# Four FFN weight units loaded ahead of the memory attention's, one read-out moved in FFN, and the output scaled by two engines

## The diff under test

The first four FFN units are loaded behind the groups `mk0`, `mk1`, `upa1` and `mk2`; before, the first two stood behind `mv0` and the next two behind the last use of an extra slot. To make room, the second pair of `w2a` slots now holds units 2 and 3, and the `w2b` slots, which share memory with the extra slots, hold units 4 and 5. ScalarE and VectorE round and split these units where they did. For chunk 4 of FFN the transposes of chunk 3 (the fourth) are read out between units 22 and 23, before they were read behind both; unit 23 is the second down unit. At the end the product with the gain is formed on VectorE ahead of the norm's factor, and the two halves are scaled by it on VectorE and on ScalarE; before, VectorE formed both halves with one operation each.

```diff
--- before.py
+++ after.py
@@ -233,7 +233,7 @@
 
 
 
-LOADS_FIRST2 = (G_MV[0], G_MV[0], EXTRA_LAST_GROUP + 1, EXTRA_LAST_GROUP + 1)
+LOADS_FIRST2 = (G_MK[0], G_MK[1], G_UPA[1], G_MK[2])
 SLOTS_FIRST2 = (G_MV[1], G_H2T[1], N_RING1_GROUPS, N_RING1_GROUPS)
 SPLITS2 = {}
 for _v, _s in enumerate(SLOTS_FIRST2):
@@ -398,14 +398,12 @@
         def unit2(v):
 
             b = v % SLOTS2
-            if EARLY2 <= b < EARLY2 + EXTRA2:
-                b -= EARLY2
-                return w2b_raw[:, b, 0, :], w2b[:, b, 0, :], w2b[:, b, 1, :]
-            if b >= EARLY2:
-                b -= EXTRA2
             if b < EARLY2 + LATE2:
                 return w2a_raw[:, b, 0, :], w2a[:, b, 0, :], w2a[:, b, 1, :]
             b -= EARLY2 + LATE2
+            if b < EXTRA2:
+                return w2b_raw[:, b, 0, :], w2b[:, b, 0, :], w2b[:, b, 1, :]
+            b -= EXTRA2
             return w2c_raw[:, b, :], w2c_lo[:, b, :], w2c_hi[:, b, :]
         (_, u_hi, u_lo, silu, hid) = phase(
             pad("pad_u", 96), ("u_hi", [P, KT, P], F32R), ("u_lo", [P, KT, P], F32R), ("silu", [P, 2, HALF], F32),
@@ -448,6 +446,7 @@
             sem("ml_full"), sem("mmax"), sem("mprob"), sem("minv"), sem("mt_full"), sem("mt_act"), sem("mt_dve"),
             sem("mav_full"), sem("om_ready"))
         swap_set, sum_ready = sem("swap_set"), sem("sum_ready")
+        gained, first_out = sem("gained"), sem("first_out")
         down_full, h3_ready, out_ready, out_done = sem("down_full"), sem("h3_ready"), sem("out_ready"), sem("out_done")
         act_step, dve_step = sem("act_step"), sem("dve_step")
 
@@ -514,13 +513,12 @@
                 if v < EARLY2:
 
                     sp.wait_ge(group_full, G_GATE[-1] + 1)
-                elif v < EARLY2 + EXTRA2:
+                elif v < EARLY2 + LATE2:
+
+                    sp.wait_ge(av_full, N_PAIRS)
+                elif v < EARLY2 + LATE2 + EXTRA2:
 
                     sp.wait_ge(group_full, EXTRA_LAST_GROUP + 1)
-                elif v < EARLY2 + EXTRA2 + LATE2:
-
-                    sp.wait_ge(av_full, N_PAIRS)
-                    sp.wait_ge(group_full, G_MV[-1] + 1)
                 elif v < SLOTS2:
 
                     sp.wait_ge(group_full, G_OM[-1] + 1)
@@ -587,8 +585,8 @@
                 what(n)
             for v in range(SPLIT_FIRST2, N_UNITS2):
                 load2(v)
-            for c in range(2):
-                sp.wait_ge(out_ready, c + 1)
+            for c, ready in enumerate((first_out, out_ready)):
+                sp.wait_ge(ready, 1)
                 sp.dma_start(out[:, blk(c, HALF)], hg[:, blk(c, HALF)]).then_inc(out_done, 16)
             sp.wait_ge(out_done, 32)
 
@@ -1233,10 +1231,13 @@
                 for v in AHEAD[c][0]:
                     round_w2(v)
                 gate(c)
-                for v in AHEAD[c][1]:
+                early = c == len(FF_CHUNKS) - 2
+                for v in AHEAD[c][1][:1 if early else 2]:
                     round_w2(v)
                 if c:
                     round_turned(G_FF[("hidt", c - 1)])
+                for v in AHEAD[c][1][1 if early else 2:]:
+                    round_w2(v)
             round_turned(G_LAST_HIDT)
             for v in AHEAD[-1]:
                 round_w2(v)
@@ -1247,6 +1248,9 @@
                                accum_out=norm[:, 2, 2 + c:3 + c]).then_inc(sq_ready, 1)
             act.wait_ge(sum_ready, 1)
             inverse_rms(2, 0.0)
+            act.wait_ge(r_ready, 3)
+            act.wait_ge(gained, 2)
+            act.activation(hg[:, HALF:D], hg[:, HALF:D], ACT.Copy, scale=norm[:, 2, 1:2]).then_inc(out_ready, 1)
 
         @block.vector
         def _(dve):
@@ -1591,10 +1595,13 @@
                 for v in AHEAD[c][0]:
                     rest2(v)
                 hidden(c)
-                for v in AHEAD[c][1]:
+                early = c == len(FF_CHUNKS) - 2
+                for v in AHEAD[c][1][:1 if early else 2]:
                     rest2(v)
                 if c:
                     rest_turned(G_FF[("hidt", c - 1)])
+                for v in AHEAD[c][1][1 if early else 2:]:
+                    rest2(v)
             rest_turned(G_LAST_HIDT)
             for v in AHEAD[-1]:
                 rest2(v)
@@ -1606,13 +1613,12 @@
                 dve.tensor_tensor(h[:, at], h[:, at], ps[:, 3 + c, :], ALU.add).then_inc(h3_ready, 1)
             dve.wait_ge(row_in[2], 16)
             dve.wait_ge(h3_ready, 2)
+            dve.tensor_tensor(hg[:, 0:HALF], h[:, 0:HALF], gain_r[:, 2, 0:HALF], ALU.mult).then_inc(gained, 1)
             dve.wait_ge(sq_ready, 2)
             dve.tensor_scalar(norm[:, 2, 0:1], norm[:, 2, 2:3], norm[:, 2, 3:4], EPS, ALU.add, ALU.add).then_inc(sum_ready, 1)
+            dve.tensor_tensor(hg[:, HALF:D], h[:, HALF:D], gain_r[:, 2, HALF:D], ALU.mult).then_inc(gained, 1)
             dve.wait_ge(r_ready, 3)
-            for c in range(2):
-                at = blk(c, HALF)
-                dve.scalar_tensor_tensor(hg[:, at], h[:, at], norm[:, 2, 1:2], gain_r[:, 2, at], ALU.mult, ALU.mult
-                                         ).then_inc(out_ready, 1)
+            dve.tensor_scalar(hg[:, 0:HALF], hg[:, 0:HALF], norm[:, 2, 1:2], None, ALU.mult).then_inc(first_out, 1)
 
 
 def tiles(w, cols):
```

## What the kernel has to compute

```python
n = rmsnorm(h)
qa, ka, va, qb, kb, vb, gate_a, gate_b = split(n @ w_in)
o_a = dilated_attention(qa, ka, va)          # 8 heads
o_b = stick_breaking(qb, kb, vb)             # 8 heads
h = h + (sigmoid(gate_a) * (o_a @ w_up_a) + sigmoid(gate_b) * (o_b @ w_up_b)) @ w_out
h = h + memory_attention(rmsnorm(h), rmsnorm(mem)) @ w_o_mem   # 4 heads
n = rmsnorm(h)
h = h + (silu(n @ w_ffn_gate) * (n @ w_ffn_up)) @ w_ffn_down
out = rmsnorm(h)
```

## Where the time went without the edit

| | before |
|---|---|
| median of 3 runs | 445.11 us (444.05 to 445.84) |
| the profiled execution | 446.06 us |
| span of its slowest core | 444.3 us (cores from 438.4 to 444.3) |
| TensorE matmul busy | 403.4 us, 91% |
| VectorE busy | 315.8 us, 71% |
| ScalarE busy | 257.8 us, 58% |
| moved by DMA | 82.02 MB, mean 185 GB/s |

### Profiler output for the unedited kernel

The page is one execution under the profiler, slowest core; times in us unless marked ns, Lnnn a source line. Parts: engine busy times, 40 slices in busy tenths (PEclk is TensorE's granted clock), DMA queues, the critical chain, the costliest instruction groups (busy, mean ns, idle before and its releaser), DMA issues.

```text
span 444.3 us, 5402 instructions; the slowest of 8 cores (438.4 to 444.3 us)
## 1 busy us (share of the span) xinstructions
PE 403.4 (91%) x2136; PEld 333.3 (75%) x2136; DVE 315.8 (71%) x352; ACT 257.8 (58%) x292; POOL 0.2 (0%) x4
## 2 busy tenths in 40 slices
PE   1999999999998999999997587999987999997993
PEld 1887888788886888889876366878865788886882
DVE  1997434567495663958977968969754999888772
ACT  3962557183453723634656478749626976766751
POOL 0000000000000000000000000000000000000000
PEclk9999999999999999999998899999999999998998
DMA  6980066061021020172378187799979999999921
GB/s 175 313 254 10 12 193 222 20 218 53 1 62 43 0 58 1 50 236 58 97 251 277 47 320 212 233 292 325 307 241 302 319 334 339 343 344 342 344 89 48
DMA packets 18777, 82.02 MB, mean 185 GB/s; under 512 B 2464, under 2 KB 2720, under 8 KB 14400
## 3 DMA queue, kind: packets, MB, share of 16 engines
q1 hardware_dynamic: 18752, 81.68, 57.6%
HBM read 80.68 MB, written 0.52 MB: 183 GB/s over the span
## 4 chain that ended last, share of the span: by engine, by line
PE 67%; DMA 13%; DVE 9%; ACT 6%; issue 3%; SPq 0%; DVEq 0%; ACTq 0%
PE ps L635 18%; PE ps L617 17%; PE ps L898 8%; PE ps L762 8%; PE ps L941 7%; DMA w2a_raw<-weights_in 7%; DMA w_raw<-weights_in 5%; PE ps L709 3%; PE ps L670 2%; PE ps L693 2%; DVE w_lo L1268 2%; DMA x_f<-x_t_in 2%; PE ps L717 1%; DVE e L1396 1%; DVE w2a L1273 1%
## 5 line engine op out<-in xcount | busy, mean ns | idle before, releaser
L1268 DVE TENSOR_TENSOR w_lo<-w_raw,w_hi 128x1024 fp32r<-128x1024 f32 x60 | 71.7, 1220 | 28.6 <-ACT w_hi L987 28.2
L987 ACT ACTIVATE w_hi<-w_raw 128x1024 fp32r<-128x1024 f32 x60 | 62.2, 1054 | 29.9 <-DMA w_raw<-weights_in 29.9
L1273 DVE TENSOR_TENSOR w2a<-w2a_raw,w2a 128x2048 fp32r<-128x2048 f32 x16 | 36.4, 2286 | 6.2 <-ACT w2a L992 6.2
L635 PE MATMUL ps<-w_hi,n_hi 128*128 128x512 f32 x112 | 36.7, 409 | 0.0
L635 PE MATMUL ps<-w_hi,n_lo 128*128 128x512 f32 x112 | 35.2, 396 | 0.0
L635 PE MATMUL ps<-w_lo,n_hi 128*128 128x512 f32 x112 | 35.1, 395 | 0.0
L992 ACT ACTIVATE w2a<-w2a_raw 128x2048 fp32r<-128x2048 f32 x16 | 30.4, 1912 | 7.6 <-DMA w2a_raw<-weights_in 7.5
L693 PE MATMUL ps<-ident,z 128*128 128x128 f32 x112 | 17.6, 295 | 13.2 <-DVE p_t L1419 7.0
L617 PE MATMUL ps<-n_hi,w_hi 128*128 128x512 f32 (+1 forms) x128 | 29.5, 372 | 0.0
L617 PE MATMUL ps<-n_lo,w_hi 128*128 128x512 f32 (+1 forms) x128 | 28.3, 362 | 0.0
L617 PE MATMUL ps<-n_hi,w_lo 128*128 128x512 f32 (+1 forms) x128 | 28.2, 362 | 0.0
(11 more groups left out here) (237 smaller groups left out, 786.2 us busy)
## 6 DMA issues: line engine op xcount, KB each, us to landing
w_raw<-weights_in SPq DMA_DIRECT2D x60, 512.0 KB, 5.8
w2a_raw<-weights_in SPq DMA_DIRECT2D x16, 1024.0 KB, 15.9
w2c_raw<-weights_in SPq DMA_DIRECT2D x9, 1024.0 KB, 15.8
w2b_raw<-weights_in SPq DMA_DIRECT2D x8, 1024.0 KB, 15.6
wx_raw<-weights_in SPq DMA_DIRECT2D x11, 512.0 KB, 7.8
x_f<-x_t_in SPq DMA_DIRECT2D x7, 512.0 KB, 11.6
gain_r<-gain_rows_in SPq DMA_DIRECT2D x3, 512.0 KB, 9.0
mem_f<-mem_t_in SPq DMA_DIRECT2D x1, 1024.0 KB, 8.6
```

What stands on the lines that cost most here:

```text
L635: ins = pe.matmul(to, a(j * per_unit + m), w[:, blk(m, HALF)], start=(j == 0 and n == 0 and m == 0), stop=(u == units[-1] and n == 2 and m ...
L987: act.activation(hi, raw, ACT.Copy).then_inc(w_rounded, 1)
L1268: dve.tensor_tensor(lo, raw, hi.bitcast(F32), ALU.subtract).then_inc(w_rest, 1)
L1273: dve.tensor_tensor(lo, raw, hi.bitcast(F32), ALU.subtract).then_inc(w2_rest, 1)
```

## Measured

The kernel now needs 1.0% more time.

Against the kernel before, the changed kernel takes 1.0103 times as long, 95% interval 1.0064 to 1.0143. That is +4.6 us on 445.11 us, so 449.7 us. Both ends of the interval lie above 1, so the slowdown is clear, though it is smaller than the 2% from which a kernel is called slower here. Four of the seven executions of the changed kernel (461.6 to 475.6 us) ran with some cores at a lower granted clock and are left out of the ratio; the profiled one is among them, with 0.91 on the cores 2 and 3 and 0.96 to 0.98 on the six others, so core 4 is shown here for both kernels, and means are over the six.

The account below looks back on a forecast made before the run. TensorE was taken to bound the kernel, with transfers deciding where it pauses. Terms: 6 - 1.2 - 2.5 - 0.7 = +1.6, less 0.4 for other cores, giving 446.3 us, range 442.0 to 450.0.

Parts of the forecast that it names:

- the first residual transposes slip by about 4 us, the second by up to 7, and TensorE stalls 6 us: Ahead of the query projection: FFN units queued before key and query units delay both transposes, costing TensorE 6 us.
- the first two units nearly fit, with 1 us of spill: Loads up to 285 us: two 1 MB FFN units go where DMA engines are 0.53 busy, spilling 1 us.
- 1.2 us come back between 315 and 335 us: TensorE idles 1.5 us from 325 to 335; ScalarE's 11.8 us wait for an FFN unit goes, returning 1.2 us.
- the 2.8 us before the third FFN unit stay: In FFN: this 2.8 us wait stays, as the unit's rounding stands behind the square sum and a table load.
- the 2.5 us for the transposed hidden values go: In FFN: TensorE's 2.5 us wait vanishes through the new order and the two units' lead.
- the shared scaling saves 0.7 us: At the end: the second output transfer waits for two 0.75 us scalings in a row; sharing them saves 0.7 us.
- 0.4 us off, as other cores need not be as tight: Allowance on the summed slowdown: cores other than the profiled one may be less tight, taking off 0.4 us.
- A rival that fell in part: the clock: Key group, rival set for the extra matmuls: the halved clock costs; 2.8 us kept, 446.5 to 447.5 us; no chance given.

## Review

### Why the prediction was right in direction and had some of its terms wrong

**The main cause.** The kernel is slower because the third and the fourth FFN weight unit, 1 MB each, were queued ahead of the last memory key unit and of the query units at a time when the DMA engines were already fully busy. With these two sent later, and everything else of the change kept, the ratio to the kernel before is 0.9985 (0.9948 to 1.0021); with them it is 1.0103 (1.0064 to 1.0143). On one core the key unit took 15.3 us from issue to landing instead of 9.2, and TensorE reached the second residual transposes 6.8 us later in the mean of the cores. The rest of the change gave back less: 1.6 us in FFN and 1.3 us at the end.

**Forecast: the first residual transposes slip by about 4 us, the second by up to 7, and TensorE stalls 6 us.** Right in mechanism, the stall a little small. Means over cores: +4.3 us at the first, +6.8 us at the second (15.7 to 22.5 us from the last mixer transposes). The order of the queue and each engine's fixed program order explain it: on one core the key unit was rounded 6.1 us later and the second query unit 9.7 us later.

**Forecast: the first two units nearly fit, with 1 us of spill.** Too small for the arrivals. With only these two early, the key unit on one core was rounded 3.1 us later than before. TensorE paid about 1 us (mean 16.7 us up to the second residual transposes, beside 15.7), because that unit had been in hand ahead of its use. That the forecast had this cost about right is luck: it left out both the larger delay and the time in hand, and they cancelled.

**Forecast: 1.2 us come back between 315 and 335 us, as ScalarE no longer waits for an FFN unit.** This step failed, at the reading of a row. The 11.8 us were the transfer's time from issue to landing; ScalarE was idle for it for 0.4 us, and TensorE did not wait for that unit. TensorE idles 1.0 us from 325 to 335 us in both kernels on the same core, in waits of 0.2 to 0.4 us that belong to the memory attention's own chain of transposes, softmax and read-outs. Nothing came back: the stretch from the second residual transposes to those for FFN went from 29.2 to 30.0 us in the mean, and without one core, whose granted clock fell to 0.66 there, it is 29.3.

**Forecast: the 2.8 us before the third FFN unit stay.** Right: 2.8 and 2.9 us. ScalarE forms the square sum, loads a table (1.28 us) and rounds the unit at once behind it, without a wait for data.

**Forecast: the 2.5 us for the transposed hidden values go.** Right for the core that was read and too large for the chip: of eight cores, three had no such wait and the mean was 1.0 us. On the two cores of the kernel before whose clock fell right behind this wait (to 0.72 and 0.80 in a window of 5 us) the next transposes came 1.5 us later than elsewhere; with this the way from the fourth to the last hidden transposes gave back 1.6 us in the mean. With the new load order alone two cores had no wait and 6.2 us up to the fifth transposes, as in the changed kernel, so the two units' lead is likely enough. What the moved read-out adds by itself was not shown.

**Forecast: the shared scaling saves 0.7 us.** Too small: the mean from the last hidden transposes to the end fell by 1.3 us (32.15 to 30.83). The terms are in these lines of core 4, before and after: the norm's factor and the scalings, and the times of the two output transfers from issue to landing.

```profile
436.04 0.20 ACT L1137 ACTIVATE norm<-norm 128x1 f32<-128x1 f32 x1
436.28 1.41 DVE L1614 SCALAR_TENSOR_TENSOR hg<-h,norm,gain_r 128x512 f32<-128x512 f32 x2 [0.51 <-ACT norm L1137]
```

```profile
DMA to landing us min/median/max: 2.1/2.6/3.1
```

```profile
439.70 0.20 ACT L1135 ACTIVATE norm<-norm 128x1 f32<-128x1 f32 x1
439.94 0.48 DVE L1621 TENSOR_SCALAR hg<-hg,norm 128x512 f32<-128x512 f32 x1
440.12 0.72 ACT L1253 ACTIVATE hg<-hg,norm 128x512 f32<-128x512 f32 x1 [0.22 <-DVE hg L1619]
```

```profile
DMA to landing us min/median/max: 2.0/2.2/2.3
```

From the end of the factor to the end of the second scaling it took 1.45 us before (436.24 to 437.69) and 0.94 after (439.90 to 440.84): 0.5 us. The slower of the two output transfers landed 3.1 us after its issue before and 2.3 after: 0.8 us, which the forecast had not counted. What shortened it was not tested. So the larger part of the gain at the end was not foreseen.

**Forecast: 0.4 us off, as other cores need not be as tight.** Not borne out. Before, the profiled core took 16.2 us from the last mixer transposes to the second residual transposes and the mean was 15.7, so the others did have more time in hand; but every core at full clock needed 20.9 us or more afterwards, so nowhere was it enough for the delay.

**The sum.** Forecast 6 - 1.2 - 2.5 - 0.7 - 0.4 = +1.2 us; measured in the mean of cores 6.8 + 0.8 - 1.6 - 1.3 = +4.7 us, and +4.6 us in time (1.0103). The range to 450.0 held it by 0.3 us. The value of 446.3 was 3.4 us short: the largest part (2.0) is the 1.2 us that never came back together with the 0.8 in their place, 0.7 of these from the one core whose clock fell; then FFN (0.9), the stall (0.8) and the allowance for other cores (0.4), less 0.6 at the end.

**A rival that fell in part: the clock.** Behind the new wait TensorE's granted clock read 0.80 and 0.86 in two windows of 10 us, and the first pass of the key group took 2.05 us instead of 1.19, as at the lower of its two levels, 1.2 GHz. From the first to the second residual transposes that core took 6.5 us instead of 3.3, 0.5 of it a wait, which looks like 2.7 us lost to the clock. With 30 extra matmuls put in front of the wait the clock stayed at 1.00 in the key group, and the second residual transposes came no earlier (22.6 us after the last mixer transposes in the mean, beside 22.5), as they waited for the query units; the ratio was 1.0104. In that kernel the clock fell further on instead, on seven of eight cores, so it does not show what the clock costs in the stretch behind.

### What to carry to other kernels

Before a load is moved up in a shared queue, list what stands behind it at that moment and when each of these units is used; only bytes that fit into idle time of the queue are free, and here the first two of four units nearly were. A transfer in the chain that ended last has its time from issue to landing beside it, and this is not the wait of the engine that uses it: here 11.8 us and 0.4 us. A gain from such a wait has to be traced to an idle time of the bottleneck; where there is none, nothing comes back. Look at all cores before pricing a wait: the slowest core showed 2.5 us where the mean was 1.0.

### What the runs showed of the hardware

- TensorE's clock fell behind a wait of 3.7 us on core 4 (0.80 and 0.86 in two windows of 10 us), and in the key group this did not delay the next transposes, whose operand came later still. Where no such wait followed it did cost: in the kernel before, on the two cores whose clock fell behind the wait for hidden values, 7.4 and 7.6 us instead of 5.9 up to the next transposes. The Trainium skill, "TensorE: Matmul & The Clock Gate", Part 1, has the throttled state as the default, released by activity; the trace agrees (on core 4, 0.80 and 0.86 behind the wait, 1.00 with extra matmuls in its place).
- Transfers issued into one queue landed in their order when the DMA engines were full: 1 MB, 512 KB, 1 MB and twice 512 KB, issued from 282.14 to 288.7 us, landed at 297.0, 298.4, 301.7, 303.2 and 304.9 us. The Trainium skill, "DMA: Bandwidth & Descriptors", section "Queues, rings and completion order", says that each engine consumes the descriptors of its ring in order; the trace agrees.
- Three hidden-layer chunks took 39.4 us on a core with a granted clock of 0.81 all along and 34.1 us at 1.00: 1.16 times as long, where 1 / 0.81 is 1.23.
- Two output transfers of 256 KB took 2.0 and 2.3 us to land when issued under 0.5 us apart; 0.7 us apart, as before, they took 2.1 and 3.1 us.
